# Rotary embedding: two multiplies on both halves at once, with tables laid out twice

## The diff under test

The cosine and sine tables hold each row of 8 values twice side by side, so that a multiply with a table covers both rotated halves (16 elements of each of 8 head halves). One multiply by the cosines and one by the sines, each of 128 elements per partition in place of 64, take the place of four multiplies. The subtract and the add stay, and read their operands with a stride of 16 in place of 8. The tables grow from [128, 128] to [128, 256] f32 each, and all buffers of stage A declared behind them lie 1 KB per partition further on. The semaphore counts are the same: the second multiply now signals what the fourth did.

```diff
--- before.py
+++ after.py
@@ -77,8 +77,8 @@
     ln2b_d = dt("ln2_b", [1, D])
     ident_d = dt("ident", [128, 128])
     tri_d = dt("tri", [128, 128])
-    cos_d = dt("cos_t", [128, 128])
-    sin_d = dt("sin_t", [128, 128])
+    cos_d = dt("cos_t", [128, 256])
+    sin_d = dt("sin_t", [128, 256])
     y_d = dt("y", [NBC * S, D], kind="ExternalOutput")
 
     def sb(name, shape, dtype, stack=es):
@@ -103,8 +103,8 @@
     hT = sA("hT", [128, 8, 512], BF16)
     qk_tm2 = [sA("qk_tm%d" % i, [128, 1024], BF16) for i in range(2)]
     rtmp = sA("rtmp", [128, 8, 64], F32)
-    cos_t = sA("cos_sb", [128, 128], F32)
-    sin_t = sA("sin_sb", [128, 128], F32)
+    cos_t = sA("cos_sb", [128, 256], F32)
+    sin_t = sA("sin_sb", [128, 256], F32)
 
     gsv2 = [sA("gsv%d" % i, [128, 512], F32) for i in range(2)]
     WTf = gsv2[0][:].rearrange("p (g t) -> p g t", t=128)
@@ -923,22 +923,20 @@
             ptile = (gb % 4) * 4 + tt
             src = banks[bank_no[g]][:, :].rearrange("p (c d) -> p c d", d=64)
             dst = qk_tm2[tt % 2][:, which * 512:(which + 1) * 512].rearrange("p (c d) -> p c d", d=64)
-            cs = cos_t[:, ptile * 8:(ptile + 1) * 8].unsqueeze(1).to_broadcast([128, 8, 8])
-            sn = sin_t[:, ptile * 8:(ptile + 1) * 8].unsqueeze(1).to_broadcast([128, 8, 8])
-            t1, t2 = src[:, :, 0:8], src[:, :, 8:16]
-            r = [rtmp[:, which * 4 + k, :].rearrange("p (c d) -> p c d", d=8) for k in range(4)]
+            cs = cos_t[:, ptile * 16:(ptile + 1) * 16].unsqueeze(1).to_broadcast([128, 8, 16])
+            sn = sin_t[:, ptile * 16:(ptile + 1) * 16].unsqueeze(1).to_broadcast([128, 8, 16])
+            rc, rs = [rtmp[:, which * 4 + 2 * k:which * 4 + 2 * k + 2, :].rearrange("p a e -> p (a e)").rearrange("p (c d) -> p c d", d=16)
+                      for k in range(2)]
             name = "rope" + kind
 
             v.wait_ge(sem("qktm"), at("qktm", (gb, tt, which)))
             if (gb, tt) != (0, 0):
                 v.wait_ge(sem("rope"), at("rope", ((gb, tt - 1) if tt else (gb - 1, 3)) + (which,)))
-            v.tensor_tensor(out=r[0], in0=t1, in1=cs, op=ALU.mult)
-            v.tensor_tensor(out=r[1], in0=t2, in1=sn, op=ALU.mult)
-            v.tensor_tensor(out=r[2], in0=t1, in1=sn, op=ALU.mult)
-            up(v.tensor_tensor(out=r[3], in0=t2, in1=cs, op=ALU.mult), name, g)
+            v.tensor_tensor(out=rc, in0=src[:, :, 0:16], in1=cs, op=ALU.mult)
+            up(v.tensor_tensor(out=rs, in0=src[:, :, 0:16], in1=sn, op=ALU.mult), name, g)
             v.wait_ge(sem(name), at(name, g))
-            v.tensor_tensor(out=dst[:, :, 0:8], in0=r[0], in1=r[1], op=ALU.subtract)
-            up(v.tensor_tensor(out=dst[:, :, 8:16], in0=r[2], in1=r[3], op=ALU.add), "rope", (gb, tt, which))
+            v.tensor_tensor(out=dst[:, :, 0:8], in0=rc[:, :, 0:8], in1=rs[:, :, 8:16], op=ALU.subtract)
+            up(v.tensor_tensor(out=dst[:, :, 8:16], in0=rs[:, :, 0:8], in1=rc[:, :, 8:16], op=ALU.add), "rope", (gb, tt, which))
 
         def sgA(gb, tt):
             gsv = gsv2[tt % 2]
@@ -1375,7 +1373,8 @@
     sin = np.sin(ang).astype(np.float32)
 
     def lay(t):
-        return np.ascontiguousarray(t.reshape(16, 128, 8).transpose(1, 0, 2).reshape(128, 128))
+        t = np.concatenate([t, t], axis=1).reshape(16, 128, 16)
+        return np.ascontiguousarray(t.transpose(1, 0, 2).reshape(128, 256))
     return lay(cos), lay(sin)
```

## The computation

```python
D_MODEL, BATCH, SEQ = 1024, 16, 2048
ROT_DIM = 16                      # DIFF_HEAD_DIM // 4

def _rope_tables(seq):
    half = ROT_DIM // 2
    inv_freq = ROPE_THETA ** (-jnp.arange(half, dtype=jnp.float32) * 2.0 / ROT_DIM)
    ang = jnp.arange(seq, dtype=jnp.float32)[:, None] * inv_freq[None, :]
    return jnp.cos(ang), jnp.sin(ang)

def _partial_rope(t, cos, sin):
    half = ROT_DIM // 2
    ...
    t1, t2, tp = t[..., :half], t[..., half:ROT_DIM], t[..., ROT_DIM:]
    return jnp.concatenate([t1 * cs - t2 * sn, t1 * sn + t2 * cs, tp], axis=-1)

def _diff_attention(q, k, v, ...):
    q = _partial_rope(q.reshape(B, S, 2 * H, d), cos, sin)
    k = _partial_rope(k.reshape(B, S, 2 * H, d), cos, sin)
    ...   # causal softmax of two halves, p0 - lam * p1, times v, RMSNorm

h = x * (1.0 + scale1) + shift1
proj = h @ w_in[l]
attn_out = _diff_attention(proj[..., :o1], proj[..., o1:o2], proj[..., o2:o3], ...)
sgu_out = _spatial_gating(gelu(proj[..., o3:]), ...)
mix = jnp.concatenate([attn_out, sgu_out], axis=-1) @ w_o[l]
x = _layernorm(ALPHA * x + gate1 * mix, ...)
ffn = _swiglu(x * (1.0 + scale2) + shift2, w_gate[l], w_up[l], w_down[l])
x = _layernorm(ALPHA * x + gate2 * ffn, ...)
```

## Where the time went without the edit

| | |
|---|---|
| time, median of 3 (lowest, highest) | 1964.99 us (1963.39, 1965.95) |
| the profiled execution's own time | 1968.21 us |
| its span, slowest core (all cores) | 1967.2 us (1956.7 to 1967.2) |
| mean granted TensorE clock of the cores | 0.968 to 0.972 of full |
| PE matmul busy | 1747.8 us (89%) |
| VectorE (DVE) busy | 924.7 us (47%) |
| ScalarE (ACT) busy | 654.8 us (33%) |
| GpSimd (POOL) busy | 222.1 us (11%) |
| chain that ended last | PE 70%, DVE 10%, DMA 7%, issue 6%, ACT 4% |

### Profiler output for the unedited kernel

One profiled execution on the slowest core, in us unless ns is written; L12 is line 12 of the kernel. 1 busy time (PEld: TensorE's weight loads), 2 busy tenths in 40 slices (PEclk: granted clock), 3 DMA queues, 4 the chain that ended last, 5 costly groups with the idle time before them and its releaser, 6 DMA issues.

```text
span 1967.2 us, 28612 instructions; the slowest of 8 cores (1956.7 to 1967.2 us)
## 1 busy us (share of the span) xinstructions
PE 1747.8 (89%) x10464; PEld 867.1 (44%) x10464; DVE 924.7 (47%) x1878; ACT 654.8 (33%) x1029; POOL 222.1 (11%) x208
## 2 busy tenths in 40 slices
PE   0888788987887898988669999999999999999998
PEld 0445344444443444444334444444444444444443
DVE  1146375654547675655561432516234262533515
ACT  0445246666643556656411111111111111111110
POOL 2123011111011111122220000100000010000001
PEclk9989889999999999999879999999999999999999
DMA  9997411101111211039298110302112030110201
GB/s 164 195 161 80 92 43 65 65 22 65 65 44 65 75 55 65 33 79 127 74 200 165 58 71 12 118 0 85 44 44 86 11 111 8 65 65 11 97 1 64
DMA packets 89052, 145.21 MB, mean 74 GB/s; under 512 B 22099, under 2 KB 59219, under 8 KB 88918
## 3 DMA queue, kind: packets, MB, share of 16 engines
q1 hardware_dynamic: 31670, 106.16, 15.8%
q0 software_dynamic: 57248, 37.23, 15.1%
HBM read 147.04 MB, written 33.55 MB: 92 GB/s over the span
## 4 chain that ended last, share of the span: by engine, by line
PE 70%; DVE 10%; DMA 7%; issue 6%; ACT 4%; POOL 2%; SPq 1%; DVEq 0%; ACTq 0%; POOLq 0%
PE pair L620 16%; PE pair L625 15%; PE bank L637 15%; PE bank L544 4%; PE pair L447 4%; ACT P L754 3%; PE pair L522 3%; DMA kT<-ada_w 3%; PE pair L490 3%; PE bank L447 2%; DMA w_in_sb<-w_in 2%; PE bank L490 2%; DMA xbuf<-x 1%; PE bank L585 1%; DVE small L901 1%
## 5 line engine op out<-in xcount | busy, mean ns | idle before, releaser
L754 ACT ACTIVATE P<-pair 128x1024 bf16<-128x1024 f32 (+1 forms) x320 | 285.4, 897 | 233.4 <-PE pair L527 142.6
L620 PE MATMUL pair<-h2T,wg_sb 128*128 128x512 bf16 x1408 | 334.3, 380 | 5.8 <-DVE ytmp L888 5.8
L625 PE MATMUL pair<-h2T,wu_sb 128*128 128x512 bf16 x1408 | 333.3, 380 | 0.0
L1082 DVE TENSOR_TENSOR gT<-pair,sg 128x512 bf16<-128x512 f32 x176 | 121.0, 691 | 441.3 <-PE pair L625 441.3
L637 PE MATMUL bank<-wd_sb,gT 128*128 128x512 bf16 x1408 | 308.6, 379 | 0.0
L811 ACT ACTIVATE sg<-pair 128x512 f32<-128x512 f32 x176 | 105.1, 597 | 558.6 <-PE pair L620 558.6
L620 PEld LDWEIGHTS pair<-h2T,wg_sb 128*128 128x128 bf16 x1408 | 138.0, 98 | 173.1 <-issue 7.9
L625 PEld LDWEIGHTS pair<-h2T,wu_sb 128*128 128x128 bf16 x1408 | 138.0, 98 | 167.0 <-issue 1.6
L637 PEld LDWEIGHTS bank<-wd_sb,gT 128*128 128x128 bf16 x1408 | 137.8, 98 | 159.8
L544 PE MATMUL bank<-V,P 128*128 128x129 bf16 x2176 | 184.4, 226 | 10.0 <-ACT P L754 9.2
L447 PE MATMUL pair<-w_in_sb,hT 128*128 128x512 bf16 x672 | 166.2, 384 | 23.4 <-DVE rtmp L938 16.5
(11 more groups left out here) (156 smaller groups left out, 1766.4 us busy)
## 6 DMA issues: line engine op xcount, KB each, us to landing
xbuf<-x SPq DMA_DIRECT2D x64, 512.0 KB, 6.6
y<-xbuf SPq DMA_DIRECT2D x32, 512.0 KB, 2.7
xt<-y SPq DMA_DIRECT2D x32, 512.0 KB, 4.6
xr<-y SPq DMA_DIRECT2D x32, 512.0 KB, 3.6
y<-xr SPq DMA_DIRECT2D x32, 512.0 KB, 2.6
wg_sb<-w_gate POOLq DMA_DIRECT2D x11, 512.0 KB, 17.4
wu_sb<-w_up POOLq DMA_DIRECT2D x11, 512.0 KB, 20.3
wd_sb<-w_down POOLq DMA_DIRECT2D x11, 512.0 KB, 38.4
```

The source lines that it names most:

```text
L620: mm = pe.matmul(banks[bg][:, :], wg[f // 2][:, kc, (f % 2) * 128:(f % 2 + 1) * 128], h2T[:, kc, :], start=(kc == 0), stop=(kc == 7))
L625: mm = pe.matmul(banks[bu][:, :], wu[f // 2][:, kc, (f % 2) * 128:(f % 2 + 1) * 128], h2T[:, kc, :], start=(kc == 0), stop=(kc == 7))
L754: a = act.activation(out=Pt[n % 3][:, :, q0:512], in_=pairs[pair_of(gb, kt)][:, :, q0:512], func=AF.Exp, scale=0.125)
L1082: i = v.tensor_tensor(out=gT[:, f, :], in0=banks[2 * (f % 2) + 1][:, :], in1=sg[f % 2][:], op=ALU.mult)
```

## A guess before measuring

In the first 950 us TensorE was taken as the longest engine, though not packed. Waits shortened by 3 us, against 0.7 us for table loads, gave net about 2 us: 1963.0 us, range 1960 to 1967 us.

## Timing with the edit

New time over old: 0.9958, so close to no change.

| | before | after |
|---|---|---|
| time, median of 6 each (lowest, highest) | 1964.34 us (1963.39, 1969.02) | 1956.82 us (1955.41, 1958.68) |
| ratio | | 0.9958, 95% interval 0.9945 to 0.9971 |
| span of the slowest core (all cores) | 1967.2 us (1956.7 to 1967.2) | 1955.5 us (1942.6 to 1955.5) |
| PE busy | 1747.8 us | 1741.7 us |
| DVE busy | 924.7 us | 915.8 us |

The kernel is 7.5 us faster, 0.4%: outside my range of 1960 to 1967 us, and nearly four times the 2 us that I forecast.

The account below looks back on a forecast made before the run.

Parts of the forecast that it names:

- The price of a group: VectorE's rotary groups: two multiplies for four make each 0.13 us shorter, 8 us of VectorE over 64 groups.
- The waits for the rotary multiplies: First 950 us: 18 TensorE waits, 0.13 us less each, make 2.3 us, 3 us with some neighbouring savings adding up.
- The load of the larger tables: Load stage with full DMA engines: 131 KB more costs an estimated 0.7 us if all of it delays a weight.
- the sum: Whole kernel: shorter TensorE waits, 3 us, against 0.7 us of table load; net about 2 us, giving 1963 us.
- a risk on the slow side: Shifted loads and releases push a TensorE stretch to a lower clock, losing 5 us, 1970 us; slower outcomes given 0.11.
- VectorE's order apart from the groups: The rest of VectorE's order, and the second half without rotary work, stay as they are: no gain counted there.
- My strongest way to more gain: VectorE's 8 us shorten its late arrivals wholesale, 1958 us; held unlikely, with 0.19 for faster by over 0.2%.

## Looking back

### Why the prediction was wrong

**The price of a group was right.** I took it that two multiplies of 128 elements start 0.20 us apart, and that a group gets 0.13 us shorter. The traces show 0.720 us from the first multiply to the subtract before and 0.590 us after, and 8.9 us less of VectorE's busy time on the slowest cores (924.7 to 915.8 us), where I had 8. The Trainium skill, in "VectorE: DVE Perf Modes", section "The TRN2 errata — SBUF-src ops pay a fixed extra latency per instruction", gives a 32-bit tensor_tensor add of N elements, 512 or 2048, as (N + 151) cycles at 0.96 GHz; carried over to these multiplies, an estimate, 64 elements more cost 67 ns. The trace is close to it: the median multiply by the cosines went from 222 ns to 287 ns.

**The waits for the rotary multiplies were right, those for the rest were missed.** I counted 18 waits of TensorE for a rotary multiply, 0.13 us each, and 3 us with neighbouring groups adding up; two more such waits, 4.2 us in all, I had left out. Over the 8 cores of the traces these waits fell from 30.1 to 27.0 us, by 3.1 us. One of them owes part of it to chance: it fell by 0.62 us, 0.36 of it by a stall of VectorE that the change moved elsewhere. Waits for VectorE's other instructions, which I took as unchanged, fell by another 1.0 us. In all, TensorE's idle time in the first stage, up to the first SiLU of the feed-forward, fell from 207.9 to 203.2 us, 4.7 us.

**The load of the larger tables showed no cost.** I had charged 0.7 us. With the doubled tables and the old four multiplies the cores took 1959.3 us on average, against 1959.2 us before (standard error of the difference 0.5, so 0.7 us is not excluded). That kernel also clears the buffers' move by 1 KB. With the new multiplies and the old tables the cores took 1950.9 us: the whole gain.

**The step that failed: the sum ended at the waits and put TensorE's clock at nothing, except as a risk on the slow side, and it took VectorE's order apart from the groups as unchanged.** The clock came out on the other side, higher. The main cause of the 8 us is that VectorE's groups are 0.13 us shorter: with one small multiply put between the two wide ones, so that a group took the old 0.72 us again, the cores took 1957.2 us, and 6 of the 8 us were gone. The shorter groups reach the end by two ways of about equal weight, idle time and the granted clock. The trace with the new tables and the old multiplies, against the one with the old tables and the new multiplies (means of the cores at 0.965 or more, 8 and 6), shows both: the stage took 1013.7 and 1006.1 us. TensorE was idle for 207.3 and 203.0 us of it, 4.3 us less, and busy for 806.4 and 803.0 us, 3.4 us less with the same matmuls, which were at 1.2 GHz for 75.4 and 66.8 us. The clock's mean over the cores says the same: it was 0.9714 before and 0.9739 after. With the two levels 0.5 and 1.0 that the traces of these cores show, 2 x (1 - 0.9714) x 1959 = 112 us at 1.2 GHz became 2 x (1 - 0.9739) x 1951 = 102 us. Work at half the clock takes twice as long (427 against 216 ns for a matmul of 512 columns), so 10 us less of it give back 5 us if TensorE is busy in all of them, and 3.7 us if it is busy in 74%, as in all such time of the trace before (81.2 of 109.1 us); both are estimates.

That the clock follows from the groups and is not chance is shown by the other kernels: the clock was 0.9742 with only the multiplies changed, 0.9715 with only the tables changed, 0.9717 with the delay put back into the group, and between the two with half of the blocks changed (0.9726 and 0.9720). The Trainium skill, in "TensorE: Matmul & The Clock Gate", section "HAM oscillation — how this bites in real kernels", says that a wait between bursts of matmuls can bring the clock down, so that the next burst starts slow. The traces agree at the waits for rotary multiplies. The longest one in the attention of block 1 (the second of the 8), on core 0, and four matmuls of the output projection behind it, before and then after the change:

```profile
256.62 0.58 PE L458 MATMUL pair<-ident_b,qk_tm 128*128 128x128 bf16 x4 [4.27 <-DVE rtmp L938]
...
260.44 1.81 PE L490 MATMUL bank<-w_o_sb,catS 128*128 128x512 bf16 x4
```

```profile
256.85 0.59 PE L458 MATMUL pair<-ident_b,qk_tm 128*128 128x128 bf16 x4 [3.65 <-DVE rtmp L936]
...
260.44 1.03 PE L490 MATMUL bank<-w_o_sb,catS 128*128 128x512 bf16 x4
```

In the 10 us from the start of the wait the granted clock is 0.66 before and 0.83 after, and the same four matmuls take 1.81 and 1.03 us. Two shorter waits beside it, 2.06 and 1.84 us, became 1.93 and 1.71 us. Behind the first, in the 10 us from its start, TensorE was at 1.2 GHz for a part on 5 of 8 cores before and on none after; behind the second on 8 cores before and on 4 after. The three together account for 4.7 of the 12.2 us less at 1.2 GHz (11.5 to 6.8 us, means of the 8 cores); with only the tables changed they had 10.7 us, with only the multiplies 6.3 us. Where the other falls of the clock went is open: they move from core to core and from run to run.

**My strongest way to more gain was the right one in part, and I gave it too little.** I had named 1958 us, with VectorE's 8 us shortening its late arrivals wholesale, and held it unlikely because the waits are few. It was argued from waits alone, without the clock. With the same small multiply behind each group, where the bank is released early but VectorE's list is as long as before, the cores took 1955.5 us: 3.6 us of gain. The other 4.3 us, down to the changed kernel's 1951.2 us, need the shorter list. The early release itself gave 1.8 us (standard error 0.6), the step from the multiply within the group to the multiply behind it.

**Where in the kernel.** With wide multiplies only in blocks 0 to 2 the cores gained 4.3 us, only in blocks 3 to 7 3.2 us. That adds to 7.5 of 8.0 us: neither place carries the gain alone.

**Open.** With the delay put back within the group 1.9 us of gain stayed (standard error about 0.5), though the waits for the rotary multiply were back at 30.6 us against 30.1 before. The groups there still have three reads of PSUM in place of four. The change also shortens VectorE's list by 128 instructions, and by that moves a stall of VectorE: 0.36 us before the longest wait of block 1 are gone in the changed kernel, and also with the delay within the group, where this wait was 3.92 us against 4.27 before and 3.65 after. That such moved stalls are a part of the 1.9 us is argued and not shown, as no run moved them with the groups left as they were. The shares of the early release and of the shorter list carry such moved stalls with them too.

### What to carry to other kernels

Where TensorE's matmuls are broken up by waits, price a shortened wait in two parts: the wait itself, and the matmuls that run at the lower clock around it. Here both came to about the same, so the idle time saved was about half of the gain. Ask too which instructions stand behind the shortened ones: here more than half of the gain came by what VectorE does next. Read the busy time at the lower clock beside the waits before a change off TensorE is called too small to see, and average the spans of all cores of several runs, not only the slowest, when a few microseconds are at stake.

### What the runs showed of the hardware

- Independent narrow operations of VectorE overlap: of 64 elements each takes 0.22 us but the next starts 0.13 us behind; of 128 elements, 0.29 us and 0.20 us. What waits for a result starts 0.32 us and 0.39 us behind the start of the last one.
- A table row read twice by a stride of zero (four dimensions, 8 x 2 x 8) costs no more than one laid out twice: a median of 287 to 288 ns for the multiply by the cosines in both kernels.
- 0.13 us less in each of 64 VectorE groups went with a mean granted TensorE clock of 0.9739 in place of 0.9714, some 10 us less of time at 1.2 GHz; with the 0.13 us put back it was 0.9717.
- Where an instruction of VectorE waits for the one before it, every 128th place of its list can cost about 0.35 us more: in the kernel before, core 0, the pair of L903 and L905 started 0.67 us apart at place 443, 0.69 us apart at place 955, and 0.31 to 0.32 us apart elsewhere. All 496 such stalls in the eight traces stand at a multiple of 128 behind place 59.
